# A depthwise convolution on VectorE: one running sum in PSUM, or two that take turns in PSUM and SBUF

## The chip, the cores and the metric

The kernel runs on one core of one Trainium2 chip. The metric is the device time of one execution in microseconds (us). Engines are named TensorE (PE in the profile), VectorE (DVE), ScalarE (ACT), GpSimd (POOL) and SyncE (SP). Three runs of the kernel before took 2912.43, 2914.14 and 2914.69 us; the median is 2914.14 us.

## The reference, cut to what matters

The program is two networks one behind the other. The first has two transformer layers with mixed attention; the second has a layer with a convolution module and a layer with windowed attention. The change touches one module only, the convolution of the second network:

```
def conformer_conv(h, pw1_w, pw1_b, dw_w, dw_b, ln_g, ln_b, pw2_w, pw2_b):
    a = h @ pw1_w + pw1_b
    u, g = jnp.split(a, 2, axis=-1)
    u = u * jax.nn.sigmoid(g)
    u = lax.conv_general_dilated(u, dw_w[:, None, :], window_strides=(1,),
        padding=[(15, 15)], dimension_numbers=("NWC", "WIO", "NWC"),
        feature_group_count=D_MODEL) + dw_b
    mu = jnp.mean(u, axis=-1, keepdims=True)
    var = jnp.mean(jnp.square(u - mu), axis=-1, keepdims=True)
    u = (u - mu) * lax.rsqrt(var + NORM_EPS) * ln_g + ln_b
    return jax.nn.silu(u) @ pw2_w + pw2_b
```

There are 1024 channels, and two sequences of 256 positions (the latent one and the context). The depthwise part gives each channel its own 31 taps: the output at position s is the sum over t of w[t] times the input at s + t - 15. All is float32.

## The kernel before

Channels lie on partitions, in 8 tiles of 128, and both sequences lie side by side, so one tile is 128 x 512. A tile's input is conv_in, padded by 15 zeros at each side of each sequence, and its output is conv_out; both are carved out of the buffer that the profile calls hidden.

Four engines share a tile's 31 taps. ScalarE multiplies the first SIDES[n] taps of tile n into a ring of four side buffers and GpSimd adds them one after the other into conv_out (L2917 for the first, which adds the bias too, L2919 for the others). In tiles 6 and 7 TensorE adds the next PE_TERMS[n] taps as matmuls with a diagonal matrix, which ScalarE writes beforehand. VectorE does the rest, one scalar_tensor_tensor for each tap (all of them go through a helper at L2183): input times weight plus the running sum. That sum, acc, lies in PSUM; the first tap takes conv_out as its addend and the last one writes conv_out. Each tap waits for the one before, by the function link. Tile 0 has no side sums.

The same stretch of time feeds the tiles. TensorE makes each tile by a matrix product in two halves; between these it runs "fills", products of another part of the network whose weights it takes raw. ScalarE applies a sigmoid (gate_of), and VectorE multiplies gate and value into conv_in; this multiplication is called the gate here, and the one of tile n is g(n). It stands at a fixed place in VectorE's order of taps: g(n+2) comes five taps before the end of tile n, for n of 2 to 5. Weights come in quarters of 256 KB through a ring of 11 slots (raw). A weight that isn't raw is split in two first: ScalarE writes high, and in this stretch GpSimd writes low (L2866). GpSimd's order is written out by hand: the four splits that belong to later tiles stand between the side sums (after the fourth sum, behind the last one, and two more), and SyncE issues a transfer into a slot only when the split that read the slot is done. Behind the last gate come five more fills on TensorE (with the terms of tiles 6 and 7 between their halves), then the mean over channels, a matmul for each tile (stat), and VectorE subtracts that mean.

Of the kernel before, what the change touches and what calls it, by code (L numbers as in the profile page):

```python
# [26 lines left out]
P = 128  # L27
D = 1024
KT = D // P
S = 256  # L30
# [14 lines left out]
NC = (S - CMP_BLOCK) // CMP_STRIDE + 1  # L45
HID = 256
TAPS = 31
SIDES = (0, 7, 9, 9, 9, 9, 9, 11)
HEAD_TILES = [0, 1, 4, 5, 6, 7, 2, 3]
LATE_FILLS = 3  # L50
LATE_FROM = 10
SUMMED = 6
CONV_FILLS = ((0, 0), (0, 1), (1, 1), (1, 1), (1, 1), (1, 1), (1, 1), (1, 1))
TAIL_FILLS = 5
PE_TERMS = {6: 6, 7: 12}
CONV_BATCHES = (4, 4, 4, 6)
PAD = (TAPS - 1) // 2
NMOD = 9
# [4 lines left out]
ALU = mybir.AluOpType  # L63
# [334 lines left out]
def build(nc, weights, consts, norms, x_in, tokens_in, ctx_in, out, n_quarters):  # L398
# [13 lines left out]
    with ExitStack() as stack:  # L412
        def sb(name, shape, dt=F32):
            return stack.enter_context(nc.sbuf_tensor(name, shape, dt))
# [4 lines left out]
        ps = stack.enter_context(nc.psum_tensor("ps", [P, 8, 512], F32))  # L419
# [11 lines left out]
        std = sb("std", [P, 512])  # L431
# [5 lines left out]
        block_kv = sb("block_kv", [P, CMP_BLOCK, 32])  # L437
# [34 lines left out]
        def carve(start, *shape):  # L472
            return carve_of(hidden[:].rearrange("p a b -> p (a b)"), start, *shape)
# [20 lines left out]
        conv_in = carve(0, KT, 2, S + 2 * PAD)  # L494
        conv_out = carve(KT * 2 * (S + 2 * PAD), KT, 512)
        side = carve(KT * 2 * (S + 2 * PAD) + KT * 512, 4, 512)
        spread_w = [block_kv[:].rearrange("p a b -> p (a b)")[:, P * i:P * i + P] for i in range(8)] + [std[:, P * i:P * i + P] for i in range(4)]
        spread_w += [carve(KT * 2 * (S + 2 * PAD) + KT * 512 + 4 * 512 + P * i, P) for i in range(4)] + [vc_diag[:, P * i:P * i + P] for i in range(2)]
        by_pe = [(n, SIDES[n] + i) for n in PE_TERMS for i in range(PE_TERMS[n])]
        side_before = [sum(SIDES[:n]) for n in range(KT)]  # L500

# [17 lines left out]
        def c(name, rows=slice(0, P)):  # L519
            s, w = place[name]  # L520
            return cst[rows, s:s + w]
# [29 lines left out]
        z_ready = sem("z_ready")  # L551
# [14 lines left out]
        dve_step = sem("dve_step")  # L566
# [7 lines left out]
        side_added = sem("side_added")  # L574
        weight_spread = sem("weight_spread")
        terms_ready = sem("terms_ready")
# [237 lines left out]
        class PE:  # L814
# [615 lines left out]
            def conv(self):  # L1430
# [12 lines left out]
                def term(i):  # L1443

                    n, t = by_pe[i]
                    if t == SIDES[n]:
                        pe.wait_ge(conv_taken, taken - KT + n + 1)
                    pe.wait_ge(weight_spread, i + 1)
                    m = self.mm(ps[:, 2 * (n % 2) + 1, :], spread_w[i], conv_in[:, n, :, t:t + S], t == SIDES[n], t == SIDES[n] + PE_TERMS[n] - 1)
                    if t == SIDES[n] + PE_TERMS[n] - 1:  # L1450
                        m.then_inc(terms_ready, 1)
# [158 lines left out]
        class Act:  # L1610
# [376 lines left out]
            def conv(self):  # L1987
# [17 lines left out]
                for n in range(1, KT):  # L2005
                    act.wait_ge(conv_taken, seen.now(conv_taken) + n + 1)
                    for t in range(SIDES[n]):
                        at = side_before[n] + t
# [122 lines left out]
        class Dve:  # L2131
# [524 lines left out]
            def conv(self):  # L2656
                v, seen = self.dve, self.seen

                for n in range(KT):
                    nc.vector.memset(conv_in[:, n, :, 0:PAD], 0.0)  # L2660
                    i = nc.vector.memset(conv_in[:, n, :, PAD + S:], 0.0)
                self.link(i)
                w = c("conv_w").rearrange("p (k t) -> p k t", k=KT)

                def gate(n):
                    v.wait_ge(sig_ready, seen(sig_ready))
                    self.stt(conv_in[:, n, :, PAD:PAD + S], ps[:, 2 * (n % 2), :].rearrange("p (a s) -> p a s", a=2), c("pw1_b")[:, n:n + 1],
                             gated[:, n % 2, :].rearrange("p (a s) -> p a s", a=2), ALU.add, ALU.mult).then_inc(conv_taken, 1)
                    v.wait_ge(conv_taken, seen(conv_taken))

                def phase(n):
                    for a in range(2):
                        for _ in range(CONV_FILLS[n][a]):
                            self.filled()
                        self.q += 2
                    self.n += sum(not raw for raw in RAW[self.s:self.q])
                    self.s = max(self.s, self.q)

                def next_gate(n):
                    v.wait_ge(quarter_done, self.q + RING)  # L2680
                    gate(n)
                    if n < KT - 1:
                        phase(n + 1)

                phase(0)
                next_gate(0)
                for n in range(KT):
                    acc = ps[:, 4 + n % 2, :].rearrange("p (a s) -> p a s", a=2)
                    part = conv_out[:, n, :].rearrange("p (a s) -> p a s", a=2)
                    first = SIDES[n]  # L2690
                    if n == 0:
                        self.link(self.ts(acc, conv_in[:, n, :, 0:S], w[:, n, 0:1], c("conv_b")[:, n:n + 1], ALU.mult, ALU.add))
                        first = 1
                    else:
                        v.wait_ge(side_added, side_before[n] + SIDES[n])
                    first += PE_TERMS.get(n, 0)
                    for t in range(first, TAPS):
                        last = t == TAPS - 1
                        i = self.stt(part if last else acc, conv_in[:, n, :, t:t + S], w[:, n, t:t + 1], part if n and t == first else acc, ALU.mult, ALU.add)
                        if last and n in PE_TERMS:  # L2700
                            self.link(i)
                            v.wait_ge(terms_ready, list(PE_TERMS).index(n) + 1)
                            i = self.tt(conv_out[:, n, :], conv_out[:, n, :], ps[:, 2 * (n % 2) + 1, :], ALU.add)
                        if last:
                            i.then_inc(z_ready, 1)
                        else:
                            self.link(i)
                        if n == 0 and t == PAD:
                            next_gate(1)
                        if n == 1 and t in (first + 3, TAPS - 3):  # L2710
                            next_gate(2 if t == first + 3 else 3)
                        if 1 < n < KT - 2 and t == TAPS - 6:
                            next_gate(n + 2)
                        if n == KT - 2 and t == first:
                            for _ in range(TAIL_FILLS):
                                self.filled()
                        if (n, t) in ((0, 18), (1, TAPS - 6), (3, first + 8), (5, first + 8)):
                            self.take_cols(7)
                assert not any(RAW[self.q:self.q + AHEAD])
                self.n += AHEAD  # L2720
                self.s = self.q + AHEAD
                v.wait_ge(z_ready, seen(z_ready, KT))
                v.wait_ge(stat_ready, seen(stat_ready))
                for k in range(0, KT, 2):
                    self.tt(conv_out[:, k:k + 2, :], conv_out[:, k:k + 2, :], ps[:, 0, :].unsqueeze(1).broadcast_to([P, 2, 512]), ALU.subtract).then_inc(dev_ready, 1)
                v.wait_ge(dev_ready, seen(dev_ready, 4))
                self.take_cols(7)
                seen(stat_ready)
                self.recip_of(512)
                v.wait_ge(rstd_ready, seen(rstd_ready, 4))  # L2730
                rstd = ps[:, 4:6, 0:S]
                for m in range(KT + 1):
                    if m < KT:
                        self.stt(in_halves(conv_out[:, m, :]), in_halves(conv_out[:, m, :]), c("conv_ln_g")[:, m:m + 1], rstd, ALU.mult, ALU.mult).then_inc(scaled_ready, 1)
                    if m >= 1:
                        k = m - 1
                        v.wait_ge(norm_ready, seen(norm_ready))
                        self.tt(r(zl[:, k, :]), conv_out[:, k, :], zh[:, k, :], ALU.subtract).then_inc(in_ready, 1)

                self.link(self.tt(cmp_s[:], c("pw2_b"), mods[:, 5, :, 0], ALU.mult))  # L2740
                self.link(self.tt(cmp_m[:], c("pw2_b"), mods[:, 5, :, 1], ALU.mult))
                for k, h, cols in pieces(512):
                    i = self.ts(x[:, k, cols], x[:, k, cols], (cmp_s, cmp_m)[h][:, k:k + 1], None, ALU.add)
                self.link(i)
                v.wait_ge(low_ready, self.n)
                self.by_tile = self.paired = True
# [212 lines left out]
```

## Time and profile before

| what | value |
|---|---|
| median of three runs | 2914.14 us |
| lowest and highest | 2912.43 and 2914.69 us |
| span of the profiled execution | 2913.3 us |
| PE busy | 2836.9 us, 97% of the span |
| DVE busy | 1541.5 us, 53% |
| ACT busy | 1281.0 us, 44% |
| POOL busy | 281.8 us, 10% |
| the convolution, from g(0) to the subtraction of the mean | 1590.6 to 1760.1 us |

The span runs from the first to the last instruction of the profiled execution; the profile gives no other time for that execution, and the span lies 0.8 us under the median of the runs. A busy share is a mean over stages with different limits, and matmuls overlap, so a PE share near 1 doesn't say that TensorE is the limit of a stage.

### The profile page before, as it was taken

The page shows a single profiled execution, that of the slowest core. Times are in us where ns is not written, and L with a number is a line of the kernel's source. Part 1 is how long each engine was busy: PE and PEld are TensorE (multiplying, and loading weights), DVE is VectorE, ACT ScalarE, POOL GpSimd, SP SyncE. Part 2 cuts the span into 40 slices and gives each one's busy share as a digit, 9 for nine tenths or more (in the row PEclk, how much of TensorE's full clock was granted, in tenths as well). Part 3 has the DMA queues.
Part 4 walks back from the last instruction along what each step waited for, and adds up shares of the span by engine and source line. Part 5 has one row for each costly group of instructions (what it writes and reads, how often), then busy time and mean ns, then how long its engine had stood idle before and what let it go on. Part 6 is the DMA issues. An engine that isn't in the chain of part 4 may idle for free.

```text
span 2913.3 us, 49287 instructions
## 1 busy us (share of the span) xinstructions
PE 2836.9 (97%) x17538; PEld 2398.8 (82%) x17538; DVE 1541.5 (53%) x2767; ACT 1281.0 (44%) x2529; POOL 281.8 (10%) x257
## 2 busy tenths in 40 slices
PE   7999999999999999999999999999999999999998
PEld 7978799799787997788887546788887888877998
DVE  5566575665675756532335885523335233367655
ACT  4455554454555445522333534423324233246544
POOL 0001220000022200000001872000000000001000
PEclk9999999999999999999999999999999999999999
DMA  7567265565562655632332783423324233235553
GB/s 252 182 180 239 88 214 186 173 193 188 176 236 81 224 181 177 196 99 96 105 96 84 258 294 106 143 87 112 101 62 145 87 101 105 69 116 172 162 186 107
DMA packets 238875, 441.19 MB, mean 151 GB/s; under 512 B 26336, under 2 KB 28384, under 8 KB 238048
## 3 DMA queue, kind: packets, MB, share of 16 engines
q1 hardware_dynamic: 237568, 432.36, 46.6%
q0 software_dynamic: 1120, 6.29, 0.6%
q8 instruction: 123, 2.02, 0.3%
q14 instruction: 64, 0.52, 0.1%
HBM read 437.50 MB, written 1.05 MB: 151 GB/s over the span
## 4 chain that ended last, share of the span: by engine, by line
PE 90%; DVE 5%; POOL 2%; DMA 1%; ACT 1%; issue 1%; SPq 0%; POOLq 0%; DVEq 0%; ACTq 0%
PE ps L846 89%; DMA raw<-weights 1%; DVE low L2180 1%; DVE hidden L2183 1%; DVE zl L2183 1%; POOL hidden L2919 1%; POOL hidden L2882 1%; ACT hidden L1623 1%; PE ps L1557 0%; DVE neg_max L2580 0%; DVE x L2186 0%; PE ps L1349 0%; DVE hidden L2180 0%; POOL hidden L2873 0%; PE ps L1122 0%
## 5 line engine op out<-in xcount | busy, mean ns | idle before, releaser
L846 PE MATMUL ps<-zh,low 128*128 128x256 f32 (+1 forms) x4160 | 1379.8, 332 | 41.9 <-DVE low L2180 27.6
L846 PE MATMUL ps<-zl,high 128*128 128x256 f32 (+1 forms) x4160 | 1367.4, 329 | 0.0
L846 PE MATMUL ps<-zh,high 128*128 128x256 f32 (+1 forms) x4160 | 1367.1, 329 | 0.0
L2180 DVE TENSOR_TENSOR low<-raw,high 128x512 fp32r<-128x512 f32 x1256 | 845.9, 709 | 452.9 <-ACT high L1623 443.4
L1623 ACT ACTIVATE high<-raw 128x512 fp32r<-128x512 f32 x1296 | 763.0, 625 | 576.3 <-PE ps L846 511.0
L846 PEld LDWEIGHTS ps<-zh,low 128*128 128x128 f32 x4160 | 795.6, 191 | 148.7 <-issue 50.9
L846 PEld LDWEIGHTS ps<-zh,high 128*128 128x128 f32 x4160 | 795.6, 191 | 69.2
L846 PEld LDWEIGHTS ps<-zl,high 128*128 128x128 f32 x4160 | 796.1, 191 | 67.3 <-issue 0.7
L2180 DVE TENSOR_TENSOR hidden<-gated,ps 128x256 f32<-128x256 f32 (+3 forms) x176 | 91.5, 520 | 580.1 <-ACT gated L1623 580.1
L1623 ACT ACTIVATE gated<-ps 128x256 f32<-128x256 f32 (+2 forms) x176 | 81.2, 462 | 508.0 <-PE ps L846 507.9
L846 PE MATMUL ps<-low,zh 128*128 128x512 f32 (+3 forms) x544 | 196.1, 361 | 0.0
L846 PE MATMUL ps<-high,zh 128*128 128x512 f32 (+2 forms) x544 | 196.1, 360 | 0.0
L846 PE MATMUL ps<-high,zl 128*128 128x512 f32 (+2 forms) x528 | 189.5, 359 | 2.1 <-DVE low L2180 2.1
L2873 POOL TENSOR_TENSOR hidden<-hidden 128x512 f32<-128x512 f32 (+1 forms) x30 | 34.0, 1132 | 1377.6 <-ACT hidden L1623 1375.4
L846 PEld LDWEIGHTS ps<-low,zh 128*128 128x128 f32 (+1 forms) x544 | 102.6, 189 | 20.2 <-issue 5.9
L846 PEld LDWEIGHTS ps<-high,zh 128*128 128x128 f32 x544 | 102.7, 189 | 18.2 <-issue 3.9
L2183 DVE SCALAR_TENSOR_TENSOR ps<-hidden,cst,ps 128x512 f32<-128x512 f32 x151 | 114.1, 756 | 5.2
L846 PEld LDWEIGHTS ps<-high,zl 128*128 128x128 f32 x528 | 99.7, 189 | 18.5 <-DVE low L2180 3.9
L846 PE MATMUL ps<-raw,cs 128*32 128x512 f32 (+1 forms) x640 | 97.8, 558 | 5.8 <-DMA raw<-weights 5.8
L2180 DVE TENSOR_TENSOR zl<-hidden,zh 128x256 fp32r<-128x256 f32 (+1 forms) x178 | 94.8, 535 | 5.4 <-ACT zh L1623 5.4
L1623 ACT ACT_TABLE_LOAD x52 | 66.7, 1283 | 61.2 <-PE ps L846 59.7
L1623 ACT ACTIVATE zh<-hidden 128x256 fp32r<-128x256 f32 (+2 forms) x182 | 88.5, 491 | 4.1 <-DVE hidden L2183 2.2
(216 smaller groups left out, 1790.3 us busy)
## 6 DMA issues: line engine op xcount, KB each, us to landing
raw<-weights SPq DMA_DIRECT2D x1634, 256.0 KB, 3.2
hidden<-norms POOLq DMA_DIRECT2D x4, 1024.0 KB, 7.0
cst<-consts SPq DMA_DIRECT2D x1, 1773.0 KB, 12.8
x<-x_in SPq DMA_DIRECT2D x1, 1024.0 KB, 6.1
x<-tokens_in POOLq DMA_DIRECT2D x1, 1024.0 KB, 12.8
x<-ctx_in POOLq DMA_DIRECT2D x1, 1024.0 KB, 6.1
out<-hidden SPq DMA_DIRECT2D x4, 256.0 KB, 2.4
```

The source lines that it names most:

```text
L846: return nc.tensor.matmul(out, lhsT, rhs, start=first, stop=last, **kw)
L1623: return nc.scalar.activation(out, in_, func, **kw)
L2180: return nc.vector.tensor_tensor(out, a, b, op)
L2183: return nc.vector.scalar_tensor_tensor(out, a, s, b, op0, op1)
L2873: nc.gpsimd.tensor_tensor(square[:, 0, 0:T], square[:, 0, 0:T], square[:, k, 0:T], ALU.add).then_inc(power_summed, 1)
L2882: nc.gpsimd.tensor_tensor(one, one, by, ALU.mult).then_inc(probs_scaled, 1)
L2919: nc.gpsimd.tensor_tensor(part, part, side[:, at % 4, :], ALU.add).then_inc(side_added, 1)
```

## The change

VectorE's taps of a tile take turns between two running sums, acc[0] in PSUM (one bank) and acc[1] in SBUF (512 columns of block_kv). A tap waits for the tap before the last, not for the last. The first tap of acc[0] is a tensor_scalar; the first tap of acc[1] takes conv_out, the side sums, as addend. The last tap of acc[0] writes conv_out. One tensor_tensor, merge, adds acc[1] to conv_out; that of tile n comes behind the first tap of tile n+1. Side sums go from 63 to 55 in all, TensorE's terms from 18 to 12, VectorE's taps from 167 to 181, with 8 merges beside them.

```diff
-SIDES = (0, 7, 9, 9, 9, 9, 9, 11)
+SIDES = (0, 6, 8, 8, 8, 8, 8, 9)
...
-PE_TERMS = {6: 6, 7: 12}
+PE_TERMS = {6: 4, 7: 8}
...
+                def after(step):
+                    v.wait_ge(dve_step, step)
+
+                def counted(i):
+                    self.steps += 1
+                    i.then_inc(dve_step, 1)
+                    return self.steps
+
+                acc = [a.rearrange("p (a s) -> p a s", a=2) for a in (ps[:, 4, :], block_kv[:].rearrange("p a b -> p (a b)")[:, 0:512])]
+                out_of = [conv_out[:, n, :].rearrange("p (a s) -> p a s", a=2) for n in range(KT)]
+
+                def merge(n, done):
+                    after(max(done))
+                    i = self.tt(out_of[n], out_of[n], acc[1], ALU.add)
+                    if n in PE_TERMS:
+                        self.link(i)
+                        v.wait_ge(terms_ready, list(PE_TERMS).index(n) + 1)
+                        i = self.tt(conv_out[:, n, :], conv_out[:, n, :], ps[:, 2 * (n % 2) + 1, :], ALU.add)
+                    i.then_inc(z_ready, 1)
+                    v.wait_ge(z_ready, seen(z_ready))
+
...
+                    first = SIDES[n] + PE_TERMS.get(n, 0)
+                    done = list(ended) if n else [0, 0]
                     for t in range(first, TAPS):
-                        last = t == TAPS - 1
-                        i = self.stt(part if last else acc, conv_in[:, n, :, t:t + S], w[:, n, t:t + 1], part if n and t == first else acc, ALU.mult, ALU.add)
...
+                        j = (t - first) % 2
+                        a, b = conv_in[:, n, :, t:t + S], w[:, n, t:t + 1]
+                        last = t >= TAPS - 2 and j == 0
+                        o = out_of[n] if last else acc[j]
+                        if done[j]:
+                            after(done[j])
+                        if t > first + 1:
+                            i = self.stt(o, a, b, acc[j], ALU.mult, ALU.add)
+                        elif j == 0:
+                            i = self.ts(o, a, b, c("conv_b")[:, n:n + 1], ALU.mult, ALU.add) if n == 0 else self.ts(o, a, b, None, ALU.mult)
                         else:
-                            self.link(i)
+                            if n:
+                                v.wait_ge(side_added, side_before[n] + SIDES[n])
+                            i = self.stt(o, a, b, out_of[n], ALU.mult, ALU.add) if n else self.ts(o, a, b, None, ALU.mult)
+                        done[j] = counted(i)
+                        if t == first and n:
+                            merge(n - 1, ended)
...
+                    ended = done
+                merge(KT - 1, ended)
```

The list of places for the diagonal matrices (spread_w) loses its first four, since acc[1] lies there.

## Rows read from the trace of the kernel before

**Rows 1.** The page: the chain that ended last, shares of the span by engine.
```profile
PE 90%; DVE 5%; POOL 2%; DMA 1%; ACT 1%; issue 1%; SPq 0%; POOLq 0%; DVEq 0%; ACTq 0%
```
**Rows 2.** Busy time by stretch, cut at the gates g(2) to g(7); DMA share, GB/s last.
```profile
1624.70:1644.20 19.50, 19.12 (x89) 10.76 (x88) 14.72 (x22) 10.33 (x18) 16.88 (x14) 1.00 0.65 226
1644.20:1663.10 18.90, 18.70 (x81) 9.86 (x81) 15.02 (x20) 9.84 (x17) 15.94 (x13) 1.00 0.78 261
1663.10:1685.60 22.50, 21.27 (x99) 12.22 (x97) 19.08 (x29) 10.44 (x18) 18.18 (x14) 1.00 0.82 272
...
1705.80:1726.80 21.00, 21.00 (x96) 11.07 (x95) 19.19 (x28) 8.76 (x15) 13.51 (x10) 1.00 0.89 304
1726.80:1751.90 25.10, 25.10 (x107) 6.93 (x105) 23.81 (x32) 7.52 (x11) 14.79 (x11) 1.00 1.02 362
```
**Rows 3.** Groups of instructions in 1590 to 1752 us: busy us, mean ns, idle.
```profile
L2183 DVE SCALAR_TENSOR_TENSOR ps<-hidden,cst,ps 128x512 f32<-128x512 f32 x151 | 114.1, 756 | 5.2
L2919 POOL TENSOR_TENSOR hidden<-hidden 128x512 f32<-128x512 f32 x56 | 73.8, 1317 | 7.5 <-POOL hidden L2919 0.4
...
L2866 POOL TENSOR_TENSOR low<-raw,high 128x512 fp32r<-128x512 f32 x24 | 31.1, 1307 | 38.6 <-ACT high L1623 38.6
```
**Rows 4.** Timeline of VectorE at g(3): start, length, instruction, idle before.
```profile
1644.24 0.75 DVE L2183 SCALAR_TENSOR_TENSOR hidden<-ps,cst,gated 128x512 f32<-128x512 f32 x1 [4.13 <-ACT gated L1623]
1645.03 0.75 DVE L2183 SCALAR_TENSOR_TENSOR ps<-hidden,cst,ps 128x512 f32<-128x512 f32 x1
1645.82 0.75 DVE L2183 SCALAR_TENSOR_TENSOR hidden<-hidden,cst,ps 128x512 f32<-128x512 f32 x1
1646.49 0.75 DVE L2183 SCALAR_TENSOR_TENSOR ps<-hidden,cst 128x512 f32<-128x512 f32 x1
```
**Rows 5.** The chain that ended last, between g(2) and g(3).
```profile
1626.32 1.57 POOL hidden L2917
...
1632.21 1.27 POOL low L2866
...
1638.29 5.11 PE ps L846 x22
```
**Rows 6.** Timeline of VectorE where it reads two SBUF operands.
```profile
395.31 4.34 DVE L2180 TENSOR_TENSOR low<-raw,high 128x512 fp32r<-128x512 f32 x4
...
1587.98 1.29 DVE L2180 TENSOR_TENSOR low<-raw,high 128x512 fp32r<-128x512 f32 x2
...
1617.62 1.74 DVE L2183 SCALAR_TENSOR_TENSOR ps<-hidden,cst 128x512 f32<-128x512 f32 x1 [0.28 <-POOL hidden L2919]
...
1667.73 0.76 DVE L2183 SCALAR_TENSOR_TENSOR ps<-hidden,cst 128x512 f32<-128x512 f32 x1
```
**Rows 7.** Timeline of GpSimd beside the rows of group 6, and without VectorE.
```profile
400.21 9.21 POOL L2898 TENSOR_TENSOR x<-x,hidden 128x256 f32<-128x256 f32 x8
...
1617.54 2.95 POOL L2866 TENSOR_TENSOR low<-raw,high 128x512 fp32r<-128x512 f32 x2
...
1628.04 4.17 POOL L2919 TENSOR_TENSOR hidden<-hidden 128x512 f32<-128x512 f32 x3
...
1666.43 4.62 POOL L2919 TENSOR_TENSOR hidden<-hidden 128x512 f32<-128x512 f32 x3
```
**Rows 8.** Timeline of VectorE: two column takes, the last tile, the subtraction.
```profile
1677.40 0.18 DVE L2276 COPY mods_raw<-ps 128x24 f32<-128x24 f32 x1 [2.58 <-PE ps L846]
...
1718.48 0.19 DVE L2276 COPY mods_raw<-ps 128x32 f32<-128x32 f32 x1 [0.99 <-PE ps L846]
...
1751.16 0.69 DVE L2180 TENSOR_TENSOR hidden<-hidden,ps 128x512 f32<-128x512 f32 x1 [0.25 <-PE ps L846]
1760.12 4.61 DVE L2180 TENSOR_TENSOR hidden<-hidden,ps 128x1024 f32<-128x1024 f32 x4 [8.27 <-PE ps L846]
```
**Rows 9.** Timeline of TensorE's end of the stage: terms, fill half, means.
```profile
1749.07 1.99 PE L846 MATMUL ps<-hidden,vc_diag 128*128 128x512 f32 x4
1750.99 1.06 PE L846 MATMUL ps<-raw,cs 128*32 128x512 f32 x8
1751.98 5.42 PE L846 MATMUL ps<-hidden,cst 128*128 128x512 f32 x12
...
1758.05 1.96 PE L846 MATMUL ps<-hidden,cst 128*128 128x512 f32 x4
```

More of the change, by code:

```diff
@@ L496, in build @@
         side = carve(KT * 2 * (S + 2 * PAD) + KT * 512, 4, 512)
-        spread_w = [block_kv[:].rearrange("p a b -> p (a b)")[:, P * i:P * i + P] for i in range(8)] + [std[:, P * i:P * i + P] for i in range(4)]
+        spread_w = [block_kv[:].rearrange("p a b -> p (a b)")[:, P * i:P * i + P] for i in range(4, 8)] + [std[:, P * i:P * i + P] for i in range(4)]
         spread_w += [carve(KT * 2 * (S + 2 * PAD) + KT * 512 + 4 * 512 + P * i, P) for i in range(4)] + [vc_diag[:, P * i:P * i + P] for i in range(2)]
@@ L2685, in conv @@
                 phase(0)
                 next_gate(0)
+                ended = None
                 for n in range(KT):
[L2688 to L2695, printed above, removed]
@@ L2696, in conv @@
-                    first += PE_TERMS.get(n, 0)
-                    for t in range(first, TAPS):
-                        last = t == TAPS - 1
-                        i = self.stt(part if last else acc, conv_in[:, n, :, t:t + S], w[:, n, t:t + 1], part if n and t == first else acc, ALU.mult, ALU.add)
-                        if last and n in PE_TERMS:
-                            self.link(i)
[L2702 to L2705, printed above, removed]
-                        else:
-                            self.link(i)
+                    first = SIDES[n] + PE_TERMS.get(n, 0)
@@ L2721, in conv @@
                 self.s = self.q + AHEAD
-                v.wait_ge(z_ready, seen(z_ready, KT))
                 v.wait_ge(stat_ready, seen(stat_ready))
```

## The prediction

> **What bounds the kernel now.** I read the chain that ended last first, since a share of busy time says nothing of a single stage. Over the program it is TensorE [rows 1], and the change touches TensorE only by six terms. So the question is what sets the pace inside the convolution, and what of that reaches TensorE. The second view is the busy time by stretch, cut at the gates, because a tile's gate is what both GpSimd and the next tiles wait for. From g(2) on the distances are 19.5, 18.9, 22.5, 20.2, 21.0 us, and 25.1 us more to the end of VectorE's taps [rows 2]; VectorE is idle for 4.8 and 3.9 us of the first two of these stretches and for 1.8 to 3.4 of the later ones, GpSimd for 2.6 to 4.3 of the first three. Neither fills a stretch alone, so there must be a loop. The chain between g(2) and g(3) shows it [rows 5]: after the gate ScalarE makes a product, GpSimd starts its first side sum 1.6 us behind the gate, adds three more, splits a weight (from 1632.21), SyncE may refill that slot, a transfer lands, TensorE works 5.1 us on it, ScalarE applies the sigmoid, and only then can g(3) run, for which VectorE sat idle 4.13 us [rows 4]. Three of the steps of this loop are GpSimd's. g(3) and g(4) end on it, and g(2) on the same loop. g(5) and g(7) are VectorE's own: the stretches before them hold a column take that waited 2.58 and 0.99 us for TensorE and cost about 1.9 us of small work each [rows 8], and VectorE came later than the sigmoid.
>
> At the end of the stage VectorE is done at 1751.16 + 0.69 = 1751.85, but TensorE first finishes the fills, runs the means of eight tiles (0.9 to 1.0 us each, the last from about 1759.0), and the subtraction starts at 1760.12 [rows 8, 9]. So VectorE has 1759.0 - 1751.85 = 7.2 us to spare there.
>
> **The change, part by part.** *Taps without the wait on the last one.* A tap that waits for the one before starts 0.79 us after it (1645.03 to 1645.82); one that doesn't starts after 0.67 (1645.82 to 1646.49) [rows 4]. With two sums a tap waits for the one before the last, which ended 0.6 us earlier, so I take 0.67. No row has a tap with both running sum and result in SBUF; the bounds are 0.60 (two splits with both inputs in SBUF take 1.29 together, 0.69 of it the second [rows 6]) and 0.79 if a wait is paid after all. I take 0.67, the same instruction.
>
> *More taps.* 181 instead of 167, and 8 merges at 0.69 plus a wait, 0.73: 181 x 0.67 + 8 x 0.73 = 127.1 us, against 167 x 0.79 less eight unlinked ones at 0.12 = 131.0. By itself that is a gain of 4 us of work on an engine that has idle time, nearly nothing.
>
> *What the second sum touches.* Half of the taps now have two SBUF inputs (conv_in and acc[1]), 86 in all with the first ones on conv_out, and so have the 8 merges. In the kernel before a tap reads one from SBUF and one from PSUM, its mean is 756 ns over 151 taps while GpSimd is adding [rows 3], so these don't disturb each other. The seven taps that start on conv_out do have two SBUF inputs, and they are the rows to look at. One started at 1617.62, 0.08 us after a GpSimd split, and took 1.74 us instead of 0.75; it ended 0.56 us after that split (1617.54 + about 1.26 = 1618.80), and the next GpSimd split was pushed back in turn, so that the two took 2.95 us instead of 2 x 1.25 to 2.54 [rows 6, 7]. Another started just ahead of a side sum at 1667.73 and was not delayed, but three sums took 4.62 us instead of 4.17 [rows 6, 7]. Far from here four splits on VectorE take 4.34 us instead of about 2.5 beside an unbroken row of GpSimd additions at 1.15 each [rows 6, 7]. So the two engines take turns: the VectorE instruction ends 0.56 us after GpSimd's, and GpSimd's next ends 1.14 us after that: a round of 1.70 us, in which GpSimd does one two-input instruction and VectorE a pair of taps (the tap on PSUM, 0.67, fits in beside GpSimd). Set that against 1.43 for a side sum alone (1.29 and a pause of 0.14; three take 4.17), 1.25 for a split that waits for nothing, and 2 x 0.67 = 1.34 for a pair of taps alone. Bounds for the round: 1.43, if a tap got in between two sums for nothing, and 2.04, both recorded lengths one behind the other (1.29 + 0.75). I take 1.70, the measured case of this very instruction.
>
> The Trainium skill has a rule for this place, in SBUF — State Buffer, "Who interferes with whom": a VectorE instruction with two SBUF inputs contends with a GpSimd instruction that reads SBUF, and whoever comes first holds the shared ports for the whole instruction. The rows agree on who is blocked and not on for how long: the whole instruction would make a round of 2.04, the rows show 1.70. By the first the sum would be that of the rival worked out last below.
>
> *The loop.* Three side sums each wait 1.70 - 1.43 = 0.27 longer and the split 1.70 - 1.25 = 0.45: 1.3 us for each tile whose gate ends on the loop. The first sum of a tile has one input and ran 1.56 us beside such a tap unharmed (the tap of 1646.49 [rows 4]); I charge nothing for it. That one side sum fewer stands behind the fourth, outside the loop, and saves nothing here. Is GpSimd free in time? Its work for a tile is 1.7 + 7 sums and 4 splits, 11 x 1.70 at most, 20.4 us, about the new distance; just free.
>
> *VectorE between two gates.* For n of 2 to 5: 23 taps and a merge, 24 instructions. The gate takes 0.79; until GpSimd's two-input work starts (1.6 + 1.7 us behind the gate) 2.5 us are undisturbed, 3.7 instructions; the other 20.3 go at 0.85: 17.2. Sum 20.5 us. Before, 22 taps and the gate were 18.1.
>
> Gate by gate, the lateness that each adds:
> - g(2), g(3), g(4): the loop, 3 x 1.3 = 3.9. VectorE's idle time shrinks from 3 or 4 us to about 1, so these don't turn over.
> - g(5): VectorE, 20.5 + 1.9 for the column take + 1.5 wait for TensorE = 23.9 instead of 22.5: 1.4.
> - g(6): the loop again, 20.2 + 1.3 = 21.5, above 20.5: 1.3.
> - g(7): 20.5 + 1.95 + 0.5 = 23.0 instead of 21.0: 2.0.
>
> g(7) is 8.6 us late. *The tail.* After it VectorE has 38 taps, 3 merges and 2 additions of terms, since side sums and terms were handed to it: 0.79 + 2.5 undisturbed, 8 rounds of 1.70 beside the sums of tile 7 = 13.6, some 21 more instructions, 14.4, and 1.3 for the terms: 32.6 us against 25.1. Of these 7.5 the spare time hides 7.2. The subtraction is 8.9 us late.
>
> *TensorE.* Six terms at 1.0 us each (1.99 for two [rows 9]) are gone, but the DMA share is 1.02 at 362 GB/s there [rows 2] and four quarters (1.05 MB) need 2.9 us by that rate, as long as two terms and a half fill take now (1.99 + 1.0): TensorE would wait for data instead. I take nothing. Its path is late by the gates anyway (5.7 to 7 us), and so the missing spare time isn't restored. The smaller spread_w, eight products fewer on ScalarE and six matrices fewer cost nothing: ScalarE is busy half of each stretch [rows 2].
>
> Sum: 2913.3 + 8.9 = 2922.2 for the profiled execution, 2923.0 against the median. Some rounds will fail to meet, since GpSimd has gaps when VectorE does; I take a tenth off and say 2922 us.
>
> **The rivals.** *No blocking for the new taps* (the single long tap of 1617.62 was something else). Then g(2) to g(4) stay, g(5) comes at its sigmoid, 2.5 us sooner, and all behind shifts with it, since the tail of VectorE is 38 x 0.67 and more, 29 us, of which the spare time hides the excess: 2914.1 - 2.5 = 2911.6. Against it stands that both engines stretch in each meeting. *TensorE is freed as well*, the one that ends on the other side: if nothing blocks and the transfers are not what holds the tail, the six terms give 5.9 us more, 2905.7. It decides when a half fill without terms runs in under 2.9 us; the DMA share of 1.02 speaks against it. *The blocking is real but absorbed*: it stretches instructions, yet the loop has play in the slots (11 quarters ahead) and GpSimd's sums meet fewer taps; at half of each step, +4, 2918. The idle time of VectorE speaks for it, the chain [rows 5], which has no gap, against it. *Whole instructions exclude each other*: a round of 2.04. GpSimd's work for a tile is then about 23.5 us and the distances between gates 23.5 to 26; the sum is 2.6 + 4.0 + 4.6 + 3.3 + 3.7 + 4.9 and 3.0 in the tail, 26 us: 2940. The 2.95 for two splits speaks against it; it would have been 3.3.
>
> **How the numbers follow.** Forecast (2916 to 2928) 0.53; absorbed 0.22; no blocking 0.12; TensorE freed too 0.06; whole instructions 0.07. About 0.2% (5.8 us) is what a measurement of this kernel can tell from no change: 2908.3 to 2920.0. The forecast's lower part and most of the absorbed case lie within it. Slower by over 0.2%: 0.44 of the forecast, 0.09 of the absorbed case and 0.07 of the last, 0.60; within: 0.09, 0.13 and 0.11 of the case without blocking, 0.33; faster: 0.01 and 0.06, 0.07. The range 2911 to 2930 leaves out the cases at 2905.7 and 2940 and a little of each edge.
>
> **What would show it.** In the profile after: taps ps<-hidden,cst,ps still 756 ns, starting 0.67 us after each other where GpSimd rests; taps block_kv<-hidden,cst,block_kv with a mean of 1.0 to 1.2 us, their ends 0.56 us after a GpSimd end; side sums with a mean of 1.5 to 1.6 us instead of 1317 ns; distances of gates near 21, 20, 24, 21, 23 us; the subtraction near 1768 us. The prediction is wrong if the new taps keep 0.75 us beside busy sums, if the gates keep their distances although sums are longer, or if TensorE's half fills behind g(7) get below 2.9 us and pull the end forward.

## The result, and the profile after

The changed kernel takes 2925.23 us (median of 6 runs, 2922.95 to 2927.73), the kernel before in the same comparison 2914.41 us (6 runs): a ratio of 1.0034, 95% interval 1.0025 to 1.0044. It is about 10 us slower. Forecast were 2922 us, in a range of 2911 to 2930, and slower with a chance of 0.60.

The span of the profiled execution grew from 2913.3 to 2923.9 us, by 10.6. From g(0) to the subtraction of the mean the stage took 169.5 us (1590.64 to 1760.12) and takes 179.1 (1589.62 to 1768.74): 9.6 us more. The stretch ahead of it is 1.0 us shorter, the one behind 2.0 longer; 1.5 us of that arise in one place far behind, which the change doesn't touch. Of the eight profiles of the experiments six have 1153.2 to 1153.7 us behind the subtraction, as the kernel before (1153.2), and two have 1155.1 and 1155.2, as the changed kernel (1155.1), one of the two without any part of the change: it is a matter of the execution.

In the page of the changed kernel GpSimd has eight instructions fewer than before (249 for 257) and is busy for longer (290.4 us for 281.8):

```profile
PE 2842.5 (97%) x17526; PEld 2399.5 (82%) x17526; DVE 1565.8 (54%) x2789; ACT 1273.6 (44%) x2515; POOL 290.4 (10%) x249
```

The groups of instructions of the stage (1590 to 1765 us), which answer to [rows 3]; L2942 and L2889 are the old L2919 and L2866:

```profile
L2183 DVE SCALAR_TENSOR_TENSOR block_kv<-hidden,cst,block_kv 128x512 f32<-128x512 f32 x79 | 77.7, 984 | 0.0
L2942 POOL TENSOR_TENSOR hidden<-hidden 128x512 f32<-128x512 f32 x48 | 73.1, 1523 | 6.1
...
L2183 DVE SCALAR_TENSOR_TENSOR ps<-hidden,cst,ps 128x512 f32<-128x512 f32 x78 | 58.1, 745 | 0.2
...
L2889 POOL TENSOR_TENSOR low<-raw,high 128x512 fp32r<-128x512 f32 x28 | 44.2, 1597 | 48.8 <-ACT high L1623 48.8
...
L2940 POOL TENSOR_SCALAR hidden<-hidden,cst 128x512 f32<-128x512 f32 x7 | 13.7, 1951 | 13.6 <-ACT hidden L1623 13.6
...
L2183 DVE SCALAR_TENSOR_TENSOR hidden<-hidden,cst,ps 128x512 f32<-128x512 f32 x8 | 5.9, 738 | 0.0
```

Read the two groups of taps against each other. The taps on PSUM kept their length (745 ns, before 756); the same instruction on the SBUF sum has a mean of 984, and with it side sums went from 1317 to 1523 and splits from 1307 to 1597 ns. Both engines grew. On VectorE only instructions that read two SBUF operands did: the last taps of acc[0] (hidden<-hidden,cst,ps) read one and write SBUF, seven of the eight ran beside a GpSimd instruction, and their mean is 738 ns, so it is the reading that counts and not the writing. On GpSimd the first side sum (L2940), with one tensor input, grew too, from 1563 to 1951 ns. A mean hides the shape of it, so here is the timeline of VectorE in tile 2 of the changed kernel, first without and then beside busy GpSimd (start, length):

```profile
1626.68 0.75 DVE L2183 SCALAR_TENSOR_TENSOR block_kv<-hidden,cst,block_kv 128x512 f32<-128x512 f32 x1
1627.34 0.75 DVE L2183 SCALAR_TENSOR_TENSOR ps<-hidden,cst,ps 128x512 f32<-128x512 f32 x1
1628.00 0.75 DVE L2183 SCALAR_TENSOR_TENSOR block_kv<-hidden,cst,block_kv 128x512 f32<-128x512 f32 x1
...
1631.44 1.12 DVE L2183 SCALAR_TENSOR_TENSOR block_kv<-hidden,cst,block_kv 128x512 f32<-128x512 f32 x1
1632.47 0.74 DVE L2183 SCALAR_TENSOR_TENSOR ps<-hidden,cst,ps 128x512 f32<-128x512 f32 x1
1633.13 1.13 DVE L2183 SCALAR_TENSOR_TENSOR block_kv<-hidden,cst,block_kv 128x512 f32<-128x512 f32 x1
1634.18 0.74 DVE L2183 SCALAR_TENSOR_TENSOR ps<-hidden,cst,ps 128x512 f32<-128x512 f32 x1
```

and the timeline of GpSimd over the same time:

```profile
1632.14 1.57 POOL L2942 TENSOR_TENSOR hidden<-hidden 128x512 f32<-128x512 f32 x1
1633.67 1.74 POOL L2889 TENSOR_TENSOR low<-raw,high 128x512 fp32r<-128x512 f32 x1
1635.38 6.47 POOL L2942 TENSOR_TENSOR hidden<-hidden 128x512 f32<-128x512 f32 x4
```

The side sum ends at 1632.14 + 1.57 = 1633.71, and the tap of 1633.13, which had been waiting since, ends at 1634.26, 0.55 us later; GpSimd's next ends at 1635.41, 1.15 us after that. A round is 1.70 us (1631.44 to 1633.13 on VectorE) and holds two taps and one GpSimd instruction. Without GpSimd the same two taps take 1.32 (1626.68 to 1628.00).

The gates, as stretches from g(2) on, answer to [rows 2]:

```profile
1625.20:1646.20 21.00, 19.37 (x89) 10.77 (x89) 17.76 (x23) 9.29 (x16) 18.33 (x12) 1.00 0.61 206
1646.20:1666.90 20.70, 20.17 (x81) 10.12 (x81) 18.70 (x22) 8.82 (x15) 18.20 (x12) 1.00 0.71 247
1666.90:1689.40 22.50, 22.50 (x96) 12.40 (x96) 22.27 (x32) 9.36 (x16) 20.04 (x13) 1.00 0.78 247
1689.40:1710.30 20.90, 19.00 (x75) 8.91 (x74) 20.69 (x26) 8.83 (x15) 18.46 (x12) 1.00 0.67 239
1710.30:1731.60 21.30, 21.30 (x95) 11.11 (x95) 21.10 (x30) 7.63 (x13) 15.37 (x10) 1.00 0.86 289
```

VectorE's idle time (the length of the stretch less the third busy time) is 3.2 and 2.0 us in the first two and 0.2 in each of the other three: from g(4) on VectorE is full, where a tap that GpSimd holds up counts as busy. Counted from g(0), g(2) to g(7) are later by 1.5, 3.0, 4.8, 4.8, 5.6 and 5.8 us. The end of the stage on VectorE answers to [rows 8]:

```profile
1762.37 0.73 DVE L2183 SCALAR_TENSOR_TENSOR hidden<-hidden,cst,ps 128x512 f32<-128x512 f32 x1
1763.03 1.09 DVE L2183 SCALAR_TENSOR_TENSOR block_kv<-hidden,cst,block_kv 128x512 f32<-128x512 f32 x1
1764.15 1.63 DVE L2180 TENSOR_TENSOR hidden<-hidden,block_kv 128x512 f32<-128x512 f32 x1
1765.82 0.69 DVE L2180 TENSOR_TENSOR hidden<-hidden,ps 128x512 f32<-128x512 f32 x1
1768.74 2.35 DVE L2180 TENSOR_TENSOR hidden<-hidden,ps 128x1024 f32<-128x1024 f32 x2 [2.23 <-PE ps L846]
```

and on TensorE to [rows 9]:

```profile
1747.45 8.65 PE L846 MATMUL ps<-raw,cs 128*32 128x512 f32 x32
1756.03 5.42 PE L846 MATMUL ps<-hidden,cst 128*128 128x512 f32 x12
...
1766.56 2.07 PE L846 MATMUL ps<-hidden,cst 128*128 128x512 f32 x2 [3.36 <-DVE hidden L2180]
```

The order has turned over: before, VectorE waited 8.27 us for the means; now TensorE waits 3.36 us for the last merge. The chain that ended last says the same. In the kernel before its last piece ahead of the subtraction is 60 us of TensorE:

```profile
1699.83 60.19 PE ps L846 x250
```

In the changed kernel it goes over TensorE, a transfer and the sigmoid to g(6), and from there over VectorE's taps and merges to the end of the last merge:

```profile
1660.99 39.43 PE ps L846 x164
...
1710.33 0.76 DVE hidden L2183
```

### The profile page after: what moved, and what is told of

Same layout as the page of the kernel before. It is cut to its first block, busy times and chain, and to the rows that moved or that the text cites. A ratio compares the mean times of both kernels' runs of the same rounds, so it can differ in the third digit from the quotient of the medians.

```text
span 2923.9 us, 49265 instructions
## 1 busy us (share of the span) xinstructions
PE 2842.5 (97%) x17526; PEld 2399.5 (82%) x17526; DVE 1565.8 (54%) x2789; ACT 1273.6 (44%) x2515; POOL 290.4 (10%) x249
## 3 DMA queue, kind: packets, MB, share of 16 engines
q8 instruction: 123, 2.02, 0.3%
## 4 chain that ended last, share of the span: by engine, by line
PE 89%; DVE 7%; POOL 1%; DMA 1%; ACT 1%; issue 1%; SPq 0%; POOLq 0%; DVEq 0%; ACTq 0%
PE ps L846 88%; DMA raw<-weights 1%; DVE hidden L2183 1%; DVE low L2180 1%; DVE block_kv L2183 1%; DVE zl L2183 1%; DVE ps L2183 1%; POOL hidden L2905 1%; ACT hidden L1623 1%; DVE hidden L2180 0%; PE ps L1557 0%; DVE neg_max L2580 0%; DVE x L2186 0%; PE ps L1349 0%; POOL hidden L2942 0%
## 5 line engine op out<-in xcount | busy, mean ns | idle before, releaser
L846 PE MATMUL ps<-raw,cs 128*32 128x512 f32 (+1 forms) x640 | 106.5, 558 | 7.5 <-DMA raw<-weights 7.5
L2183 DVE SCALAR_TENSOR_TENSOR x<-ps,mods,x 128x256 f32<-128x256 f32 x80 | 35.0, 479 | 98.0 <-PE ps L846 98.0
```

Of the source, the lines that this page charges most:

```text
L846: return nc.tensor.matmul(out, lhsT, rhs, start=first, stop=last, **kw)
L2183: return nc.vector.scalar_tensor_tensor(out, a, s, b, op0, op1)
```

## The experiments

Eight kernels in two groups of four, each group on one chip with runs of the kernel before between them (33 and 22 runs, medians 2916.11 and 2915.21 us). Two theories were put against each other in the first group. A: VectorE and GpSimd take turns whenever both read two SBUF operands, and this makes the lateness. B: the 14 taps and 8 merges handed to VectorE make it.

**1. Both sums in PSUM.**

```diff
-acc = [... for a in (ps[:, 4, :], block_kv[:].rearrange("p a b -> p (a b)")[:, 0:512])]
+acc = [... for a in (ps[:, 4, :], ps[:, 5, :])]
```

> The changed kernel with one edit: the second running sum lies in PSUM too (bank 5), so a tap has one SBUF input again; taps, side sums and terms stay as changed. Theory A (VectorE and GpSimd take turns whenever both read two SBUF operands, and that makes the lateness): taps start 0.67 us after each other at all times, the mean side sum falls from 1523 to about 1320 ns, g(2) to g(4) lie at their old distances, g(5) comes at its sigmoid, 2.5 us before its old place, the subtraction 3 to 6 us sooner than in the kernel before, since VectorE is no longer late and TensorE has six terms fewer: 2908 to 2912 us. Theory B (the 14 taps and 8 merges handed to VectorE make the lateness): nothing much changes, 2921 to 2926 us.

Measured: 2912.42 us, ratio 0.9988 (0.9979 to 0.9997), span 2910.6. The groups of its stage:

```profile
L2183 DVE SCALAR_TENSOR_TENSOR ps<-hidden,cst,ps 128x512 f32<-128x512 f32 x157 | 105.2, 747 | 0.2
...
L2942 POOL TENSOR_TENSOR hidden<-hidden 128x512 f32<-128x512 f32 x48 | 63.0, 1312 | 6.1
```

All 157 taps are short again and the side sums are back at 1312 ns; the same number of taps, merges and side sums, and 13 us less. B falls, and A's cause stands: the place of the second sum alone makes the lateness. A's details came in part only. g(4) was to be at its old place and is 2.5 us late; g(5) was to be 2.5 us ahead of its old place and lies 94.8 us after g(0), where it was (95.0), since its sigmoid came later than in the kernel before; the subtraction is 1.5 us sooner after g(0) (168.0, before 169.5) and not 3 to 6. The gain is instead on TensorE, behind g(5) (below).

**2. Both sums in PSUM, old counts.** The edit of 1, and SIDES, PE_TERMS and spread_w as in the kernel before.

```diff
-SIDES = (0, 6, 8, 8, 8, 8, 8, 9)
-PE_TERMS = {6: 4, 7: 8}
+SIDES = (0, 7, 9, 9, 9, 9, 9, 11)
+PE_TERMS = {6: 6, 7: 12}
```

> Both running sums in PSUM, with the side sums and terms of the kernel before (63 and 18): the taking of turns alone. Theory A: the work of VectorE falls by some 15 us, but g(2) to g(4) end on the loop and TensorE sets the end, so only the 2.5 us of g(5) come through: 2911 to 2913 us. If six terms fewer matter on TensorE, this one is 3 us slower than the run with both sums in PSUM and the new split; if the split is without weight the two are equal. Theory B: faster than the run with the new split.

Measured: 2914.48 us, ratio 0.9994 (0.9985 to 1.0003). Taking turns alone, without contention, is worth nothing that can be told: the gates have no use for a faster VectorE. The 2.5 us of g(5) did not come through (95.2 us after g(0)); the quicker taps only made VectorE's wait ahead of the column take longer, 3.21 us instead of 2.58. The subtraction comes 170.8 us after g(0), in run 1 168.0. So the new counts are worth about 2 to 3 us (2.1 between the medians). They are two things at once, eight side sums fewer on GpSimd and six terms fewer on TensorE; they are parted below, at TensorE's terms.

**3. One sum, new counts.** The two count lines of the change in the kernel before, and nothing else.

```diff
-SIDES = (0, 7, 9, 9, 9, 9, 9, 11)
-PE_TERMS = {6: 6, 7: 12}
+SIDES = (0, 6, 8, 8, 8, 8, 8, 9)
+PE_TERMS = {6: 4, 7: 8}
```

> The kernel before with the new counts alone: 55 side sums, 12 terms, 181 taps on VectorE, one running sum in PSUM, each tap waiting for the last. Theory A: one tap more before each of g(5) and g(7), 0.8 us each, and 31.8 instead of 25.1 us after g(7), of which the spare 7.2 us hide the 6.7: 2914 to 2917 us. Theory B: most of the lateness is here already, 2920 us or more.

Measured: 2916.02 us, ratio 0.9999 (0.9989 to 1.0008). 181 taps that each wait for the last cost nothing that can be told: VectorE's taps end 168.4 us after g(0) instead of 161.2, and the spare time ahead of the subtraction (169.7 after g(0)) takes it. A second blow to B.

**4. The SBUF sum for tiles 6 and 7 only.**

```diff
-acc = [... for a in (ps[:, 4, :], block_kv[:].rearrange("p a b -> p (a b)")[:, 0:512])]
+halves = lambda a: a.rearrange("p (a s) -> p a s", a=2)
+second = [halves(ps[:, 5, :]) if n < 6 else halves(block_kv[...][:, 0:512]) for n in range(KT)]
+first_sum = halves(ps[:, 4, :])
...
-                    i = self.tt(out_of[n], out_of[n], acc[1], ALU.add)
+                    i = self.tt(out_of[n], out_of[n], second[n], ALU.add)
...
+                    acc = (first_sum, second[n])
```

> The changed kernel, but the second running sum lies in SBUF only for tiles 6 and 7 and in PSUM for tiles 0 to 5. It parts the lateness of the gates (5.8 us up to g(7) in the profile of the changed kernel) from that of the tail (3.8 us). Theory A: g(2) to g(7) as with both sums in PSUM, some 2.5 us before their old places, then about 34 us to the end of VectorE's taps as in the changed kernel (one tile's disturbance less), so that the subtraction comes about where it was in the kernel before: 2913 to 2917 us. Rival (the tail alone is what counts, and lateness of gates is made good by TensorE): 2921 us or more.

Measured: 2915.63 us, ratio 0.9999 (0.9990 to 1.0008). In its profile g(7) lies 133.1 us after g(0), 3 us before its old place, the taps end 33.5 us after that, and the subtraction is at 167.9. Only g(7) came as early as expected: g(2) and g(3) are at their old places, g(4) is 1.4 us late, g(5) and g(6) are 0.7 and 1.0 us early. The tail's longer work fits into the spare time as long as the gates are on time. The rival (the tail alone is what counts) falls; the runs of this kernel spread more than the others (2911.3 to 2921.2) and the profile is of one of the shorter (2912.54), so I read no more than that from it.

**5 to 8. The loop.** The chain of run 1 goes through the same loop for each of g(2) to g(5): first side sum, three more, the split, SyncE, the transfer, TensorE. Here from g(2) to g(3) (start, length):

```profile
1623.43 0.76 DVE hidden L2183
...
1625.03 1.58 POOL hidden L2940
...
1629.63 1.30 POOL hidden L2942
1630.93 1.26 POOL low L2889
1632.21 0.33 SPq L772
...
1633.06 4.36 DMA raw<-weights
...
1637.46 5.11 PE ps L846 x22
...
1642.60 0.70 ACT gated L1623
```

If this is the limit, the split can be had earlier. One edit, in three kernels (and once with 0 instead of 1):

```diff
-                    if t == 3 and n < KT - 1:
+                    if t == 1 and n < KT - 1:
                         low_of(n + 1, 3)
```

Both sums in PSUM, the split behind the second side sum: 

> Both running sums in PSUM with the new split, and GpSimd splits the weight that stood behind the fourth side sum of a tile behind the second one: two side sums (2 x 1.43 = 2.9 us) leave the loop from gate to gate. Theory L (that loop sets the distances of the gates, as the chain of the run with both sums in PSUM shows for g(1) to g(5)): distances of about 20 fall to 17 to 18, where VectorE's own 16.9 us and column takes begin to set them; g(7) some 10 us sooner, and the end about as much, 2902 to 2906 us. Rival T (TensorE and the transfers need these 20 us anyway, the loop only looks tight): no change, 2911 to 2914 us.

Measured: 2907.62 us, ratio 0.9971 (0.9959 to 0.9983). The distances from g(1) on are 17.1, 18.4, 18.0, 23.2, 17.4 and 21.9 us; g(7) is 5.5 us sooner than in run 1 and the subtraction 4.5, and the time lies 1.6 us above the expected range. Theory L is right for four of the six distances. The two with a column take grew instead, from about 20 to 22 and 23 us: the chain ahead of g(5) now goes over all of GpSimd's side sums of that tile and two splits behind them, a transfer (4.2 us), TensorE (10.2 us), the column take and eight taps. So VectorE waits for TensorE in the middle of its taps (2.74 us), and half of the expected gain is gone. GpSimd still stands at the head of the chain, with splits that the edit did not move.

The same behind the first side sum: 

> The same, with that split behind the first side sum. Theory L: the loop is 1.4 us shorter still, but VectorE's 16.9 us for a tile and its column takes are now the limit: like the run with the split behind the second sum, or up to 4 us faster. Rival T: no change.

Measured: 2906.79 us, ratio 0.9964 (0.9951 to 0.9978), the fastest kernel of all. The two intervals overlap; that it beats the one before it is not shown.

The kernel before with the split behind the second side sum: 

> The kernel before with only that split moved from behind the fourth side sum to behind the second. One running sum, 22 taps at 0.79 and the gate are 18.1 us for a tile, 20 with a column take. Theory L: distances 18 to 20 instead of 19 to 22.5, g(7) 5 to 7 us sooner, 2908 to 2911 us, less of a gain than with both sums in PSUM. Rival T: no change.

Measured: 2911.49 us, ratio 0.9985 (0.9976 to 0.9994), 0.5 us above the expected range. The distances from g(1) on are 17.2, 18.6, 19.1, 22.5, 19.1 and 22.4 us, so here too the two with a column take did not get shorter; g(7) is 3.1 us sooner than in the kernel before, not 5 to 7, and the subtraction 2.4.

The changed kernel with the split behind the second side sum: 

> The changed kernel with only that split moved in the same way. Theory A says that VectorE's SBUF taps and GpSimd's two-input work exclude each other, 20.5 us for a tile on VectorE and 20.1 to 20.4 on GpSimd, whatever the order of GpSimd's work: so nearly nothing is gained here, gates stay 20 to 21 us apart, 2919 to 2924 us, though the same edit gains 8 us or more with both sums in PSUM. Rival (the lateness of the changed kernel is only the longer loop, 1.3 us a tile): the gain is as large as with both sums in PSUM, 2914 us or less.

Measured: 2921.72 us, ratio 1.0020 (1.0011 to 1.0029). By the ratios to the kernel before, the edit gained 0.14% here, 0.17% with both sums in PSUM and 0.15% on the kernel before, so my condition "8 us or more there" failed and the times alone don't part the two readings. The gates do, in part: g(3) comes 6.0 us sooner than in the changed kernel, which the expectation "20 to 21 us apart" had excluded (the distances up to it are 18.8 and 17.8), but g(5) only 2.7 and g(7) 1.9, and the subtraction 1.9 against 4.5 with both sums in PSUM. That fits a second limit behind the loop, the work of two engines that exclude each other. The distances from g(3) on are 22.3, 24.2, 20.7 and 22.3 us: the last two fit my sum of 20.5 us for VectorE, 22.4 with a column take, and the first two are 1.8 us longer. The profile names the engine ahead of g(4) and g(5): GpSimd works from 1624.72 to 1663.6 without a pause, the first side sum behind g(3) starts 3.5 us after that gate instead of 1.6 because GpSimd is not yet done with the tile before, and the chain to g(5) follows GpSimd from g(2) on up to 1662.4, and then a transfer, TensorE (9.4 us) and the column take. No run changed GpSimd's work alone to prove it.

## Why the prediction was right, and where its terms were off

The sign, the mechanism and the size were right (8.9 us worked out for the stage, 9.6 measured). That the size came within 1 us is in part luck, since three terms were off and nearly made good for each other: g(7) was 2.8 us less late than worked out (5.8 for 8.6), the tail 2.3 us longer (9.8 for 7.5), and 1.2 us less of it was hidden (6.0 for 7.2).

*The round of 1.70 us* was the step on which all hung, taken from one tap of the kernel before. In the changed kernel 58 of the 94 taps and merges with two SBUF inputs take over 0.85 us, and each of the 58 ends 0.55 or 0.56 us after a GpSimd instruction. Beside an unbroken row of side sums the round is 1.70 us, not the 2.04 of the rival with whole instructions. A tap without contention starts 0.66 to 0.67 us after the last, on SBUF as on PSUM, though its recorded length is 0.75: recorded lengths overlap, and can't be added up to a round. The means were forecast as 1.0 to 1.2 us for the new taps and 1.5 to 1.6 for side sums; they are 0.98 and 1.52.

*The loop, 1.3 us for each of g(2) to g(4).* Measured: 1.5, 1.5 and 1.8. From the start of the first side sum to the end of the split GpSimd took 8.53, 8.57 and 8.20 us, where it had taken 7.14, 7.15 and 7.10. The term left out is the first side sum, which I had charged nothing: in the first two of these loops it grew by 0.4 and 0.5 us, while one of the three sums behind it kept its length (1.29 or 1.30). I had judged it by one tap, which began 0.63 us after it; the sums that grew had a tap with two SBUF inputs under way as they began. In the third loop the first sum kept its 1.56 us, so of the 1.8 only 1.1 is GpSimd's, and 0.7 come between the split and the gate; in run 1, without contention, g(4) was 2.5 us late as well.

*g(5) and g(7), 1.4 and 2.0 us; measured 0.0 and 0.2.* The step that failed is in "g(5) and g(7) are VectorE's own": VectorE's work was sized well, but the column take's wait for TensorE was added on top of it. That wait (2.58 and 0.99 us [rows 8]) is gone in the changed kernel, since VectorE arrives later. For g(5) this is all of the miss: 20.5 + 1.9 without the 1.5 is 22.4, and the distance is 22.5, as before. A wait is no fixed cost: slower work ahead of it fills it, quicker work makes it longer (3.21 us in run 2, 0.96 in run 3, which has more taps), and g(5) lies 95.2 and 94.9 us after g(0) in these two runs, 95.0 in the kernel before. For g(7) the wait of 0.5 us is the smaller part. GpSimd does 9 instructions behind g(6) instead of 12 and was done 4.4 us before g(7), so that about three rounds less held up VectorE, 3 x (1.70 - 1.34) = 1.1 us of the 20.5. And g(6), 1.3 worked out, was 0.8 late.

*The tail, 7.5 us longer, 7.2 hidden; measured 9.8 longer, 6.0 hidden.* VectorE needs 34.9 us from g(7) to the end of its work. I had counted rounds beside tile 7's side sums and forgot the eight splits that GpSimd does next: before, they began at 1754.90, when the taps were over; now they begin at 1758.85 and stretch the last three SBUF taps (1.09 to 1.11 us instead of 0.75) and the last merge to 1.63 us. This conflict came about only through the lateness itself. Hidden was less, because TensorE, having stood idle for 3.36 us, took 2.07 us for the last mean (below).

*TensorE's six terms, taken at nothing.* Four half fills without terms took 8.65 us, 2.16 each, not the 2.9 that I had worked out from the transfers' rate; that weights had landed in the ring ahead of them is the likely reason and was not tried. That was one of my signs of being wrong, and half of it came true: the half fills are shorter, but in the changed kernel they did not pull the end forward. Three halves lost their terms, which by themselves would be 3 x (2.9 - 2.16) = 2.2 us. Runs 1 and 2, which differ in the counts alone, have the subtraction 2.8 us apart, but TensorE's tail, from the first two half fills to the means, gives only 0.9 of it (29.0 and 29.9 us), because the two half fills ahead of the first terms took longer in run 1. First run 1, then run 2:

```profile
1720.30 3.81 PE L846 MATMUL ps<-raw,cs 128*32 128x512 f32 x16
...
1749.29 5.42 PE L846 MATMUL ps<-hidden,cst 128*128 128x512 f32 x12
```
```profile
1722.40 2.33 PE L846 MATMUL ps<-raw,cs 128*32 128x512 f32 x16
...
1752.26 5.42 PE L846 MATMUL ps<-hidden,cst 128*128 128x512 f32 x12
```

The other 1.9 us are there before the tail begins (130.9 and 132.8 us after g(0)), when no term has been run; up to that point the two kernels differ in the side sums and in the taps that VectorE does in their place. In the changed kernel all of this is lost behind VectorE; in run 1 it is the gain. The rival "TensorE is freed as well" was right about the half fill, wrong about its price (5.9 us) and about the blocking.

The rival "absorbed" was half right as well: VectorE's wait for TensorE took up the delay at g(5) and g(7). The tail gave it back.

## What to carry to other kernels

Before a running sum is moved from PSUM to SBUF, count the SBUF inputs of the instruction: here taps with two of them took turns with GpSimd's sums and splits, and both got slower, GpSimd too, whose work may be the one on the path. A shorter chain of dependent instructions is worth only what the engine's idle time is not already giving; find the loop first (here four side sums, a split and a transfer), since an edit of one number there, in the kernel before, gained as much (0.15%) as the whole change did with both sums in PSUM (0.12%). And when a stage gets later, look at what runs next to its end now that did not before.

## What the runs showed of the hardware

The means at the end of the stage show TensorE's clock. After 3.36 us without work (all but 0.2 us of 3.5), the mean of the last tile took 2.07 us, where it takes 1.10 in an unbroken row (the one at 1762.10). The stretches of the changed kernel, with the granted clock behind the busy times:

```profile
1763.00:1766.50 3.50, 0.20 (x1) 0.00 (x0) 3.43 (x4) 0.00 (x0) 3.50 (x3) 0.96 0.58 167
1766.50:1768.70 2.20, 2.14 (x3) 1.11 (x4) 0.01 (x1) 0.00 (x0) 2.20 (x3) 0.50 0.62 193
```

The granted clock is 0.50, the lower of its two levels (1.2 instead of 2.4 GHz), as the mean runs. In run 3, where TensorE had waited only 0.68 us for the same instruction, it took 1.12:

```profile
1757.82 1.10 PE L846 MATMUL ps<-hidden,cst 128*128 128x512 f32 x2
1759.60 1.12 PE L846 MATMUL ps<-hidden,cst 128*128 128x512 f32 x2 [0.68 <-DVE hidden L2180]
```

So TensorE, having waited for the last instruction of a late engine, paid about 1 us more here on top of the wait.

The other thing I had not expected is that GpSimd's first side sum, with one tensor input and a scalar operand, is stretched too, but not always: six of the seven took 2.00 to 2.02 us, one 1.56. One of each, and the merge that runs beside the second:

```profile
1626.84 2.02 POOL L2940 TENSOR_SCALAR hidden<-hidden,cst 128x512 f32<-128x512 f32 x1 [2.06 <-ACT hidden L1623]
...
1647.83 1.56 POOL L2940 TENSOR_SCALAR hidden<-hidden,cst 128x512 f32<-128x512 f32 x1 [1.80 <-ACT hidden L1623]
...
1649.12 0.68 DVE L2180 TENSOR_TENSOR hidden<-hidden,block_kv 128x512 f32<-128x512 f32 x1
```

Each of the six stretched ones had a tap with two SBUF inputs already under way as it began (here the tap of 1626.68, 0.16 us ahead) and a second one 1.16 to 1.22 us after its start (1628.00). The one at 1647.83 had a one-input tap under way as it began, and the merge, with two SBUF inputs, began 1.28 us after it. In the kernel before a tap with two SBUF inputs that began 0.63 us after such a sum left it at 1.56. So an overlap alone does not stretch it; whether it is the tap under way at its start or the second one that does was not parted.
